# First layer's recurrence: each block's value projection moved into the next round

**Profile.** How to read it: one execution, slowest core, us unless ns; L and a number is a source line. 1 busy time by engine, 2 the same in 40 slices (tenths; PEclk the granted TensorE clock), 3 DMA queues, 4 the chain that set the end, 5 groups by cost and what they waited for, 6 DMA issues and landing times.

```text
span 3318.6 us, 45706 instructions
## 1 busy us (share of the span) xinstructions
PE 3212.3 (97%) x19390; PEld 2036.0 (61%) x19390; DVE 1625.9 (49%) x3199; ACT 787.0 (24%) x1796; POOL 370.0 (11%) x291
## 2 busy tenths in 40 slices
PE   7999989999999999999999999999999999999999
PEld 3466567788884658788886455555445547444344
DVE  5576765879652227789732666664123215011111
ACT  2333332211013026211002333332223312111111
POOL 0011111232010000132101111113000001100000
PEclk9999989999999999999999999999999999999999
DMA  6322203456641320266522111110211115799996
GB/s 215 119 80 88 66 25 95 127 165 190 203 140 39 89 77 1 64 190 191 179 76 77 51 39 39 39 39 1 83 48 45 48 55 203 310 421 421 421 421 272
DMA packets 355772, 452.47 MB, mean 136 GB/s; under 512 B 25712, under 2 KB 282992, under 8 KB 331760
## 3 DMA queue, kind: packets, MB, share of 16 engines
q1 hardware_dynamic: 355568, 449.55, 39.6%
HBM read 445.27 MB, written 4.20 MB: 135 GB/s over the span
## 4 chain that ended last, share of the span: by engine, by line
PE 88%; DVE 6%; DMA 3%; ACT 2%; issue 1%; POOL 0%; POOLq 0%; SPq 0%; DVEq 0%; ACTq 0%
PE bank L79 86%; DMA A<-in_w_up 2%; PE bank L82 2%; ACT A L87 1%; DVE A L70 1%; DVE A L76 1%; DMA W<-in_w_up 1%; DVE SM L76 1%; DVE A L73 1%; DVE H L70 0%; ACT SM L87 0%; DMA A<-in_x 0%; DVE X L73 0%; ACT H L87 0%; DVE A L2557 0%
## 5 line engine op out<-in xcount | busy, mean ns | idle before, releaser
L79 PE MATMUL bank<-A 64*64 64x64 f32 (+6 forms) x8800 | 882.8, 284 | 31.3 <-DVE A L76 14.0
L79 PEld LDWEIGHTS bank<-A 64*64 64x64 f32 (+3 forms) x8800 | 684.1, 156 | 303.5 <-issue 91.3
L79 PE MATMUL bank<-A,W 128*128 128x256 f32 (+1 forms) x2240 | 722.8, 476 | 1.2 <-ACT A L87 0.7
L79 PE MATMUL bank<-H,W 128*128 128x512 f32 (+2 forms) x1712 | 653.3, 525 | 18.9 <-ACT H L87 14.8
L79 PEld LDWEIGHTS bank<-A,W 128*128 128x128 f32 x2240 | 415.9, 190 | 240.7 <-issue 201.5
L79 PEld LDWEIGHTS bank<-H,W 128*128 128x128 f32 (+1 forms) x1712 | 308.9, 190 | 260.2 <-issue 222.4
L87 ACT ACTIVATE A<-bank 128x512 f32<-128x512 f32 (+4 forms) x469 | 194.0, 419 | 1073.8 <-PE bank L79 1006.3
L79 PE MATMUL bank<-A,H 128*64 128x512 f32 (+2 forms) x1224 | 309.6, 572 | 3.8 <-DMA A<-in_w_up 2.6
L70 DVE TENSOR_TENSOR A<-bank,A 128x256 f32<-128x256 f32 (+1 forms) x350 | 157.2, 461 | 187.3 <-PE bank L79 166.6
L70 POOL TENSOR_TENSOR A<-A 128x512 f32<-128x512 f32 (+1 forms) x103 | 146.5, 1429 | 734.6 <-PE bank L82 357.9
L87 ACT ACTIVATE A<-A 128x512 f32<-128x512 f32 (+1 forms) x238 | 136.9, 610 | 358.9 <-DVE A L70 339.9
(11 more groups left out here) (189 smaller groups left out, 2639.6 us busy)
## 6 DMA issues: line engine op xcount, KB each, us to landing
A<-in_w_gate SPq DMA_DIRECT2D x47, 1024.0 KB, 22.9
W<-in_mod_w SPq DMA_DIRECT2D x45, 1024.0 KB, 7.4
A<-in_w_up SPq DMA_DIRECT2D x42, 1024.0 KB, 19.4
A<-in_w_down SPq DMA_DIRECT2D x35, 1024.0 KB, 27.3
W<-in_mlp_up SPq DMA_DIRECT2D x64, 512.0 KB, 5.4
W<-in_mlp_down SPq DMA_DIRECT2D x128, 256.0 KB, 4.0
W<-in_w_mod SPq DMA_DIRECT2D x24, 1024.0 KB, 5.2
W<-in_w_up SPq DMA_DIRECT2D x22, 1024.0 KB, 19.2
```

Of the source, the lines that this page charges most:

```text
L79: return self.e.matmul(o, l, r, start=start, stop=stop, skip_group_check=True)
```

**Old kernel.**

| What | Before |
|---|---|
| median time of the runs | 3318.0 us |
| the profiled execution's own time | 3320.65 us |
| its span | 3318.6 us |
| granted TensorE clock, mean of the span | 0.982 |
| TensorE busy, share of the span | 97% |
| VectorE busy | 49% |
| starts of rounds 4, 5, 6, 7 and 8 in the chain of waits | 228.35, 279.03, 329.73, 380.42, 431.11 us |
| issue of block 6's key weights, then of round 6's first modulation half | 305.60, 306.65 us |

**Computes.**

```python
xr, xw, xk, xv, xa, xg = (h + xx * mu[j] for j in range(6))
r = xr @ wr
w_log = -jax.nn.softplus(-(w0 + jnp.tanh(xw @ w1) @ w2)) - 0.5
k = xk @ wk
v = xv @ wv
...
y = wkv7_scan(rh, split_heads(decay), kh, vh, -kk, kk * ah)
...
bonus = jnp.sum((rh * kh * r_k), axis=-1, keepdims=True) * vh
y = (y + bonus)
return (y * g) @ wo, v_first
```

**Change tried.** A table `FETCHED` now orders the projections of a round: first the value of the block before (`late` is 1), then key and receptance of the round's own block. So the value products of block c stand in steps 2 and 5 of round c+1 (they stood in steps 14 to 23 of round c), the key products in steps 8 and 11 (they stood in 2 and 5), and the receptance products in steps 14 to 23 (they stood in 8 and 11). Round 0 has no value, and a round 8 part of `fetch` is added for the value of block 7. The PSUM evictions by ScalarE move with them. The order of the loads and the slots are as before.

```diff
--- before.py
+++ after.py
@@ -857,6 +857,7 @@
             return (off, (0, P), (128,), a["rw_g2"][0:128, cs]), (off + 128, (0, 32), (128,), a["rw_g2"][128:160, cs])
 
         FILL = {2: 4, 5: 4, 8: 4, 11: 4, 14: 2, 15: 1, 17: 3, 22: 1, 23: 1}
+        FETCHED = ("v", 2, 1), ("k", 0, 0), ("r", 1, 0)
 
         def sp_fetch(sp, ct):
             cs = slice(ct * 128, ct * 128 + 128)
@@ -870,34 +871,41 @@
             for slot in range(24):
                 for n in range(n, n + FILL.get(slot, 0)):
                     j, k = divmod(n, KT)
-                    name, key = ("k", "r", "v")[j], ("rv", ct) if j == 2 else ("rk", ct)
+                    name, turn, late = FETCHED[j]
+                    c = ct - late
+                    if not 0 <= c < 8:
+                        continue
+                    key = ("rv" if late else "rk"), c
                     s_, there = ring[key]
-                    v = wv(s_, 1024 * (j % 2), (0, P), (8, 128))
-                    b = fbank(ct, j)
+                    v = wv(s_, 1024 * (turn % 2), (0, P), (8, 128))
+                    b = fbank(c, turn)
                     if k == 0:
                         pe.wait_ge(ring.sems[s_], there)
                         pe.wait_ge(*left[b])
-                    pe.wait_ge(s_dv, ndv["xm", (1, 0, 2)[j], k])
-                    m = pe.mm(BK[b][:, :], v[:, k, :], xm[(1, 0, 2)[j]][:, k, :], k == 0, k == 7)
+                    pe.wait_ge(s_dv, ndv["xm", (1, 0, 2)[turn], k])
+                    m = pe.mm(BK[b][:, :], v[:, k, :], xm[(1, 0, 2)[turn]][:, k, :], k == 0, k == 7)
                     if k == 7:
-                        if j:
+                        if turn:
                             npe.mark_next("free", *key)
-                        m.then_inc(s_pe, npe(name, ct))
-                        left[b] = (s_ac, nac[name, ct])
+                        m.then_inc(s_pe, npe(name, c))
+                        left[b] = (s_ac, nac[name, c])
                 n += 1 if slot in FILL else 0
                 if slot == 17 and ct in (1, 2):
                     pe_row0(pe, ct - 1)
                 yield
 
         def ac_fetch(ac, ct):
-            for j, (name, dst) in enumerate((("k", Kb2), ("r", Rb2), ("v", V2))):
+            for j, (name, turn, late) in enumerate(FETCHED):
                 yield from idle((6, 6, 11)[j])
-                if ct >= 2:
-                    ac.wait_ge(s_dv, ndv["bo", ct - 2])
-                    if j == 2:
-                        ac.wait_ge(s_pe, npe["tok", ct - 2, 0])
-                ac.wait_ge(s_pe, npe[name, ct])
-                ac.act(dst[ct % 2], BK[fbank(ct, j)][:, :], COPY).then_inc(s_ac, nac(name, ct))
+                c = ct - late
+                if not 0 <= c < 8:
+                    continue
+                if c >= 2:
+                    ac.wait_ge(s_dv, ndv["bo", c - 2])
+                    if late:
+                        ac.wait_ge(s_pe, npe["tok", c - 2, 0])
+                ac.wait_ge(s_pe, npe[name, c])
+                ac.act((Kb2, Rb2, V2)[turn][c % 2], BK[fbank(c, turn)][:, :], COPY).then_inc(s_ac, nac(name, c))
             yield
 
 
@@ -1375,13 +1383,13 @@
             turned = s_ac, nac["x", 7]
             left = {0: turned, 1: turned, 2: turned, 3: (s_ac, nac["lo", 1])}
             rounds(lambda c: pe_fetch(pe, c, left), lambda c: pe_prep(pe, c, left), lambda c: pe_scores(pe, c, left),
-                   lambda c: pe_chain(pe, c), lambda c: pe_post(pe, c, left), beside={11: lambda: pe_wo0(pe)})
+                   lambda c: pe_chain(pe, c), lambda c: pe_post(pe, c, left), beside={8: lambda: pe_fetch(pe, 8, left), 11: lambda: pe_wo0(pe)})
 
         def ac_rwkv(ac):
             ac_normed(ac, "mix0", h3, gs, mod0[:, 0:8])
             ac_lora(ac)
             ac.ln_exp()
-            rounds(lambda c: ac_fetch(ac, c), lambda c: ac_prep(ac, c), lambda c: ac_scores(ac, c), lambda c: ac_chain(ac, c), lambda c: ac_post(ac, c))
+            rounds(lambda c: ac_fetch(ac, c), lambda c: ac_prep(ac, c), lambda c: ac_scores(ac, c), lambda c: ac_chain(ac, c), lambda c: ac_post(ac, c), beside={8: lambda: ac_fetch(ac, 8)})
 
         def gp_rwkv(gp):
             gp.e.memset(mods[:, 222:223], 1e-12).then_inc(s_gp, ngp())
```

**Estimate beforehand.** Rounds 4 to 7 were bound by a chain of 7.7 us from VectorE's decay evictions, then 43.01 us on TensorE. From 3318 us, 2 gained at the front, 2 lost in round 8 and 28 lost to late loads gave 3346, between 3330 and 3362.

**Outcome.** The edit cost 1.2% of the run time.

The changed kernel takes 3359.61 us (median of 4 runs, 3349.81 to 3361.1) against 3316.91 us for the kernel before it (median of 4, 3314.91 to 3319.28). The ratio is 1.0123 with a 95% interval of 1.011 to 1.0135: slower by 42.7 us, 1.2%. The profiled execution has a span of 3357.5 us, 38.9 us more than that of the kernel before.

The account below looks back on a forecast made before the run.

Parts of the forecast that it names:

- the cause forecast: Weight queue: key and receptance slot freed at step 23, not 11, so modulation loads behind it go out late and VectorE waits.
- about 1 us of slack: Start of a round: TensorE's own spare time before it must wait along with a late VectorE, about 1 us.
- the cost of a late load: Rounds 2 to 7: VectorE's wait for the first modulation half costs 4 to 5.5 us each, say 4.7, 28 us in all.
- the landing: First modulation half: lands 6.6 us or more after issue, 7.6 to 9 us into the round; VectorE wants it at 3.5.
- The front: Kernel's start, where round 0 loses eight products: gain of 2 us, since VectorE's mixing is near its limit there too.
- Round 8: Gains eight products, some 7 us of TensorE; its waits take in much of that, so 2 us lost.
- The way to the other side: Loads land within 3.5 us or the wait hides behind value products: 3313 us; chances 0.05 for faster, 0.07 for same.

**Why the prediction was right, and which sizes were off.**

The kernel became slower by 42.7 us, and the cause forecast is the cause measured. The slot of key and receptance weights is given back by the last receptance product, which the change moves to the round's last step. The queue issues in order, so the modulation weights behind that load go out only then, and VectorE, in order too, waits for them ahead of what TensorE needs next, from round 3 on the copy of the recurrence's state. Three runs show it. With the modulation loads put ahead of the key and receptance loads in the changed kernel, its time was 3312.8 us against 3317.0 for the kernel before. With only that slot's release moved to the round's end in the kernel before, the time was 3367.6 us against 3317.0, and rounds 2 to 7 became 41.3 us longer, against 45.2 in the changed kernel. With the loads of the changed kernel as late as ever, but VectorE's modulation products later in the round, behind the state copy, it was 3303.9 us against 3318.3. VectorE waited 42.2 us for those weights in rounds 1 to 7 of the changed kernel, and not at all in these rounds of the kernel before.

The Trainium skill, "Perfetto Trace Analysis", section "Tensor Engine Instruction (MATMUL, LD_WEIGHTS)", says that ScalarE, VectorE and GpSimd are strictly first in, first out. This trace agrees: in round 5 TensorE had written the state copy's input by 292.99 us, and the copy started at 299.48, behind the product that had waited 6.24 us.

Point by point:

- The forecast had rounds 4 to 7 set by 7.7 us of VectorE at the start and 43 us of TensorE. That held: with the modulation loads put first they were 50.68 to 50.70 us again, so the moved products are free there.
- It gave TensorE about 1 us of slack against a late VectorE, which it did not take off. There was none: in round 5 VectorE's first modulation product came 6.33 us later after the round's end than before, and TensorE's long piece 6.32 us later (16.21 us after it instead of 9.89).
- The step that was mis-sized is the cost of a late load, "4 to 5.5 us in each of rounds 2 to 7, say 4.7", 28 us in all. Rounds 2 to 7 became 45.2 us longer, 4.8 to 9.2 us each. Two things were missed in it. The first is the landing: the forecast took 6.6 us from issue to landing as its lower bound, the median of first and second modulation halves together. In the kernel before, the first halves, which had the 1 MB of key and receptance weights just ahead of them, had already taken 7.6 to 8.2 us. In the changed kernel they took 7.7 to 8.8 us, and VectorE started on them 9.1 to 9.9 us after the round's end, where 7.6 to 9 was forecast. It waited 5.5 to 6.2 us.
- The second was left out: TensorE's clock. In round 5 TensorE had idled 2.27 and then 4.25 us, its granted clock was 0.74 in that stretch and 0.50 in the next 3.27 us, and the same two instructions that took 1.13 us in the kernel before took 2.08, twenty small ones 1.33 instead of 0.80. From there to the round's last projection it took 42.39 us where it had been 40.79, so 1.6 us. The other 6.3 us of this round's 7.9 are VectorE's later start (9.85 us after the round's end instead of 3.52). Where the granted clock stayed at 1.00, in round 3, the round grew by 4.8 us, less than its wait of 5.5; in round 2, at 0.90, by 9.2 us, more than its wait of 5.8. That the clock makes up these two differences too was not worked out.
- The Trainium skill, "TensorE: Matmul & The Clock Gate", section "What's actually happening", says that the gate has two states, 1.2 and 2.4 GHz, and none between. The 0.50 of 305.44 to 308.71 us and the 1.00 after it agree; the 0.74 between them fits a stretch that holds both.
- Round 1 was not counted as a loss, and it was none: VectorE waited 6.63 us and the round grew by 0.86 us. By the program, the scores begin in round 2 and the state copy in round 3, so nothing that TensorE needs early stood behind the wait yet. TensorE opened the round with value products and waited for no weights. In the run with only the release moved, TensorE opens rounds with key products instead: it waited 5.24 us for their weights in round 1, which grew by 7.35 us. So the new order of the products also kept TensorE clear of the late load.
- The front was to give 2 us and gave 6.0. The forecast had VectorE's mixing near its limit there, and it was not: VectorE still waited 6.65 us for TensorE when it opened round 1. With the modulation loads put first the front gave 6.2 us.
- Round 8 was to lose 2 us and became 1.3 us shorter in the changed kernel. With the modulation loads put first it kept its length.

That the time fell into the range, 3330 to 3362 us, is in part luck. Rounds 1 to 7 alone make 3316.9 + 46.1 = 3363 us; the front and round 8, counted as nothing in sum, gave 7.3 us back.

Added up from the first modulation product of round 0: -6.0 us, +46.1 in rounds 1 to 7, -1.3 in round 8, so +38.9 us when round 9 opens, which is also the difference of the profiled executions. What lies outside cancels: the part ahead of that product was 4.9 us shorter than before (75.06 against 79.91) and the part from round 9 on 4.9 us longer; in the run with VectorE's products moved they were 1.5 and 4.7 us shorter. The first of these differences already stands where round 0's modulation weights are issued (59.80 and 54.96 us), and from round 9 on no product is moved. No cause was looked for, nor for the 3.8 us by which the difference of the medians (42.7) is larger.

The way to the other side was said to be that the wait hides or the loads land in time, so that only the front's gain stays, with 3313 us. With the gain of 2 us that the forecast counted that would be 3316 us, so 3313 does not follow from it. The 3312.8 us measured with the modulation loads put first are close to it, but with a front that gave 6.2 us and not 2. So the rest of the change is worth some 4 us there (0.17%, interval 0.06 to 0.29%), and with VectorE's products moved instead 14 us were measured (0.40%, interval 0.26 to 0.54%).

**What to carry to other kernels.**

When products are moved, ask which of them gives back a buffer, what the queue has to load into it, and what stands behind that load: a late release delays every transfer after it, also those for an engine that the change does not touch. Then look where that engine waits in its own order, for here waits of 5.5 to 6.2 us ahead of the critical chain cost 4.8 to 9.2 us a round, and the same late loads cost nothing when they were asked for behind it. Move the wait or the load before giving up the change: a few steps' difference in VectorE's program turned +1.2% into -0.4%.

**What the runs showed of the hardware that was not expected.**

Added work need not take time. Round 8 has eight more products in the changed kernels, an estimated 7 us of TensorE (four took 3.60 us), and they made it no more than 0.1 us longer in any. Stretches from state copy to state copy, of the kernel before, then of the kernel after:

```profile
432.48:474.87 42.39, 33.22 (x587) 26.86 (x582) 30.61 (x74) 16.19 (x40) 5.59 (x5) 0.84 0.02 5
```

```profile
467.74:508.88 41.14, 34.68 (x604) 24.84 (x598) 29.83 (x75) 16.61 (x41) 5.58 (x5) 1.00 0.21 55
```

Before, TensorE was granted 0.84 of its clock there; with the products added it was granted 1.00 and was through 1.25 us earlier. The run with VectorE's products moved had 1.00 and 41.15 us, the one with the modulation loads put first 0.96 and 42.47 us. Among the three kernels with the added products, the length goes with the granted clock. It does not do so alone: the kernel with only the release moved has no added products, was granted more than the kernel before, 0.88, and took longer, 43.44 us:

```profile
477.07:520.51 43.44, 32.71 (x588) 24.93 (x582) 30.59 (x74) 16.11 (x40) 6.03 (x5) 0.88 0.20 54
```

Whether the added products kept the clock up, and what they alone cost, was not tried.

The other is how much a load in front costs: in rounds 4 to 7 the first 1 MB of modulation weights landed 5.0 to 6.1 us after its issue where it went ahead of the key and receptance weights, and 8.2 to 8.8 us behind them.
